# Two more chunks of the input projection beside the latent heads, four instead of six beside the attention units

**Profile.** The page is one execution under the profiler, slowest core; times in us unless marked ns, Lnnn a source line. Parts: engine busy times, 40 slices in busy tenths (PEclk is TensorE's granted clock), DMA queues, the critical chain, the costliest instruction groups (busy, mean ns, idle before and its releaser), DMA issues.

```text
span 2376.8 us, 31224 instructions
## 1 busy us (share of the span) xinstructions
PE 2282.2 (96%) x12660; PEld 1667.1 (70%) x12660; DVE 1250.2 (53%) x2164; ACT 756.5 (32%) x1194; POOL 710.1 (30%) x328
## 2 busy tenths in 40 slices
PE   7988888989999999999999999999999999999999
PEld 3555466744444687678888888888767887888887
DVE  5565566554655616753456766110486336667600
ACT  2345223131111434332343332223544224333311
POOL 2421000020000242234444444444323444444443
PEclk9999899999999999999999999999999999999999
DMA  4243100068999432123332332223212332333322
GB/s 175 71 106 98 47 2 2 2 253 343 420 420 418 160 112 71 50 75 98 98 95 93 97 97 85 93 101 107 80 45 71 98 98 89 98 98 98 98 84 94
DMA packets 78078, 287.52 MB, mean 121 GB/s; under 512 B 6992, under 2 KB 8400, under 8 KB 77296
## 3 DMA queue, kind: packets, MB, share of 16 engines
q1 hardware_dynamic: 74512, 279.27, 33.8%
q0 software_dynamic: 1152, 4.19, 0.4%
q10 hardware_dynamic: 2272, 2.06, 0.3%
HBM read 277.83 MB, written 16.06 MB: 124 GB/s over the span
## 4 chain that ended last, share of the span: by engine, by line
PE 83%; DVE 8%; DMA 3%; issue 3%; ACT 2%; ACTq 0%; SPq 0%; POOL 0%; DVEq 0%; another core or an unknown queue 0%
PE bank L2105 12%; PE bank L2106 12%; PE bank L2107 12%; PE bank L2253 3%; PE bank L2254 3%; PE bank L2255 3%; DMA arena<-in_stream 3%; PE bank L1665 3%; PE bank L1697 2%; DVE arena L479 2%; PE bank L992 2%; PE bank L2090 2%; PE bank L2091 2%; PE bank L2092 2%; DVE arena L485 2%
## 5 line engine op out<-in xcount | busy, mean ns | idle before, releaser
L1840 POOL TENSOR_TENSOR ring_low<-ring,W_high 128x1024 fp32r<-128x1024 f32 x252 | 605.9, 2405 | 1106.2 <-ACT W_high L489 1106.2
L2105 PE MATMUL bank<-H_high,W_high 128*128 128x512 f32 x1408 | 555.0, 394 | 7.9 <-ACT arena L489 5.9
L489 ACT ACTIVATE W_high<-ring 128x1024 fp32r<-128x1024 f32 x264 | 279.8, 1060 | 857.8 <-PE bank L2107 551.7
L2107 PE MATMUL bank<-H_high,ring_low 128*128 128x512 f32 x1408 | 548.3, 389 | 0.0
L2106 PE MATMUL bank<-H_low,W_high 128*128 128x512 f32 x1408 | 548.0, 389 | 0.0
L2105 PEld LDWEIGHTS bank<-H_high,W_high 128*128 128x128 f32 x1408 | 264.3, 188 | 78.0 <-issue 23.2
L2107 PEld LDWEIGHTS bank<-H_high,ring_low 128*128 128x128 f32 x1408 | 264.2, 188 | 55.4
L2106 PEld LDWEIGHTS bank<-H_low,W_high 128*128 128x128 f32 x1408 | 264.4, 188 | 55.2 <-issue 1.9
L479 DVE TENSOR_TENSOR arena<-bank,root 128x512 f32<-128x512 f32 x116 | 79.7, 688 | 293.3 <-PE bank L2107 293.1
L485 DVE SCALAR_TENSOR_TENSOR arena<-arena 128x512 f32<-128x512 f32 (+3 forms) x64 | 118.0, 1844 | 98.9 <-ACT arena L493 98.3
L489 ACT ACTIVATE arena<-bank 128x512 f32<-128x512 f32 (+4 forms) x183 | 78.0, 444 | 271.6 <-PE bank L956 73.7
(11 more groups left out here) (295 smaller groups left out, 3249.6 us busy)
## 6 DMA issues: line engine op xcount, KB each, us to landing
ring<-in_stream SPq DMA_DIRECT2D x288, 512.0 KB, 3.6
arena<-in_stream SPq DMA_DIRECT2D x31, 2048.0 KB, 12.6
arena<-in_stream SPq DMA_DIRECT2D x31, 1024.0 KB, 9.8
sorted_x<-in_zero_row SPq DMA_DIRECT2D x4, 2048.0 KB, 13.0
arena<-sorted_x SPq DMA_DIRECT2D x15, 512.0 KB, 15.6
X<-in_x SPq DMA_DIRECT2D x2, 1024.0 KB, 8.0
ring<-in_stream SPq DMA_DIRECT2D x1, 2048.0 KB, 22.4
out<-X SPq DMA_DIRECT2D x8, 256.0 KB, 7.0
```

The lines of the kernel that those rows point to most:

```text
L489: return S.activation(o, i, f)
L1840: return G.tensor_tensor(ring_low[:, slot, :], ring[:, slot, :], W_high[:, s % 2, :].bitcast(F32), ALU.subtract)
L2105: mm(ps[:, :], wh[:, k, :], H_high[:, k, :], start=k == 0, stop=False)
L2107: i = mm(ps[:, :], wl[:, k, :], H_high[:, k, :], start=False, stop=k == KD - 1)
```

**Starting point.**

- median of 3 runs: 2377.16 us (2375.09 to 2381.49)
- the profiled execution: 2378.72 us, its span 2376.8 us
- TensorE busy in the span: 2282.2 us (96%)
- VectorE, ScalarE, GpSimd busy: 1250.2, 756.5, 710.1 us
- heads 6 and 7, 136.05 to 154.10 us: 18.05 us: TensorE busy 13.27, VectorE 10.85, ScalarE 7.55; granted clock 0.91
- attention, 154.10 to 245.30 us: 91.20 us: TensorE busy 81.91, VectorE 53.12, ScalarE 45.49; granted clock 0.94

**Reference program.**

```python
def hybrid_layer(x, positions, g_mix, w_in, g_cq, w_uq, g_ckv, w_uk, w_uv, g_qn, g_kn, ...):
    h = rms_norm(x, g_mix)
    proj = h @ w_in                       # 512 x 1024 times 1024 x 2208
    c_q = proj[..., :MLA_Q_RANK]
    c_kv = proj[..., MLA_Q_RANK:MLA_Q_RANK + MLA_KV_RANK]
    k_rope = proj[..., MLA_Q_RANK + MLA_KV_RANK:MLA_IN]
    feat = proj[..., MLA_IN:]             # read by the recurrent branch only
    mla_out = rms_norm(mla_group(c_q, c_kv, k_rope, positions, ...), g_mla_out)
    rw_out = rwkv7_group(feat, rw_mu, ...)
    x = x + jnp.concatenate([mla_out, rw_out], axis=-1) @ w_o
    x = x + hier_moe(rms_norm(x, g_ffn), ...)
    return x

def mla_group(...):                       # 8 heads; per head and block of 128 queries:
    ...
    q = rms_norm(q, g_qn)
    k = rms_norm(k, g_kn)
    ...
    scores = jnp.einsum('bqhd,bkhd->bhqk', q[:, q0:kend], k[:, :kend]) * scale
    probs = jax.nn.softmax(jnp.where(causal, scores, -jnp.inf), axis=-1)
    outs.append(jnp.einsum('bhqk,bkhd->bqhd', probs, v[:, :kend]))
```

**Change tried.** The seventh and the eighth head get a chunk each, win12 and win13, in the same two halves as the first six heads. The units keep win14 to win17, in the same three pieces, a new chunk every seven units: pieces stand in units 0 to 2, 7 to 9, 14 to 16 and 21 to 23, where before they stood in units 0 to 2, 5 to 7, 10 to 12, 15 to 17, 20 to 22 and 25 to 27. The job list, from which the banks are dealt out, and ScalarE's copies follow from the same two names. What is computed, and by how many instructions, stays.

```diff
-WIN_BESIDE_HEADS = 6
-WIN_BESIDE_UNITS = {5 * j + i: (12 + j, ks) for j in range(6) for i, ks in enumerate((range(0, 3), range(3, 6), range(6, 8)))}
+WIN_BESIDE_HEADS = 8
+WIN_BESIDE_UNITS = {7 * j + i: (14 + j, ks) for j in range(4) for i, ks in enumerate((range(0, 3), range(3, 6), range(6, 8)))}
```

**Estimate beforehand.** TensorE was taken to bound the kernel where a chunk stands beside other work, elsewhere the chain of norms or softmax. Heads +4.0 us and attention -6.5 us sum to -2.5 us: 2374.5 us predicted, range 2369.5 to 2380 us.

**Outcome.** About level: a run takes 0.35% more time than it did.

The kernel after takes 2387.11 us (median of 8 runs, 2384.04 to 2389.71); the kernel before took 2377.74 us in 8 runs beside them. The ratio is 1.0035, with a 95% interval of 1.0024 to 1.0046: the change makes the kernel slower by 0.35%. The two medians lie 9.4 us apart, a quotient of 1.0039; the ratio is an estimate of its own from the same runs. The profiled execution of after took 2384.04 us, the fastest of the eight, and its span is 2382.1 us against 2376.8 us.

What follows compares the result with a forecast made beforehand.

Steps and rivals of the forecast that it cites:

- With chunks they should take 2 x 11.04 = 22.1 us: Heads: the two heads without a chunk take 18.05 us together; given chunks, this stretch grows by 4.0 us.
- A chunk taken out then saves 3.2 us, and two save 6.5 us: Attention: three units holding a chunk take 7.7 us, three without pieces 4.5 us; bounds for two chunks 4.5 or 8.6 us.
- Idle time that moves may take such a stretch along: Clock, granted at 0.91 in the two idle heads and 0.94 in the attention: moved idle time may move low clock too.
- The slower end: Attention: units without pieces leave TensorE waiting 1.8 us each at lower clock, giving back hardly 2 us; kernel 2380 us.
- Nothing later changes: After the attention: the recurrent branch starts when the last head is through, so the attention's saving reaches the end.

**Why the prediction was wrong.**

The forecast was 2374.5 us, between 2369.5 and 2380 us, and most likely no difference over 0.3%. The kernel takes 2387.1 us, 9.4 us more than before (ratio 1.0035, 1.0024 to 1.0046). A unit is one head and one block of 128 queries in the attention; a piece is one of the three parts of a chunk of the input projection, which TensorE runs beside a unit.

**The main cause is TensorE's clock.** Taking two chunks out of the attention left TensorE waiting in runs of four units without other work. The granted clock fell to its lower level behind these waits, and the scores, the turns of the probabilities and the first matmuls of three pieces ran at it. With short fill matmuls in those waits, and nothing else changed, the kernel took 2377.9 us, 1.4 us more than the kernel before in the runs beside it (ratio 1.0004, 0.9994 to 1.0014): 8.0 of the 9.4 us were gone. The same kind of fill in the kernel before was worth 1.5 us (ratio 0.9991, 0.9978 to 1.0004). The mean granted clock of a run was 0.985 with the change, 0.9905 with the fill and 0.989 before; over the runs of before 0.001 goes with 1.87 us, so by that line 0.004 is 7.5 us. The Trainium skill, "TensorE: Matmul & The Clock Gate", section "What's actually happening", says that the clock gate follows how busy the engine has lately been and knows the levels 1.2 and 2.4 GHz. The trace agrees: after 1.48 busy us in 4, the clock in the next 4 us was 0.56. Not every such wait does it: in the profiled execution with later splits, told next, waits of 1.83 us at 187 and 208 us left the clock at full.

**The second cause is GpSimd.** With the chunks in the heads, two of GpSimd's splits of weights into high and low parts run at 160.7 to 171.4 us, the first over the end of the pieces of units 1 and 2, the second beside units that hold none. There VectorE's scaling of 128 columns took 2.21 us in place of 0.29, and that of 512 columns 2.00 us in place of 0.49, each ending 0.1 and 0.3 us behind GpSimd's subtraction, and TensorE waited 2.87 and 0.88 us at the turns of this stretch. Before the change such collisions were there too, one VectorE instruction taking 2.33 us in place of 0.75, but beside pieces, and TensorE had no wait there. With the splits held back to the products with the values, where VectorE has little to do, the two scalings took 0.29 and 0.49 us again, the four units without pieces here 6.6 us in place of 9.4, the attention of the profiled execution fell from 90.6 to 84.2 us, and the kernel took 2381.5 us, 5.0 us more than before: 4.3 us were gone, though the intervals of the two ratios overlap (1.0024, 1.0012 to 1.0035). At the same mean clock the runs with later splits lie about 4 us below those of the kernel after. The Trainium skill, "SBUF — State Buffer", section "SBUF: two separate sides", says that VectorE and GpSimd share a pair of ports, which one of them holds for a whole instruction when VectorE's instruction runs in a mode with two ports or has two inputs in SBUF. The rows of the scalings agree with it; they show neither the port nor the mode.

Point by point:

- "With chunks they should take 2 x 11.04 = 22.1 us": right. Heads 6 and 7 took 22.08 us for 18.05 us, 4.0 us more.
- "A chunk taken out then saves 3.2 us, and two save 6.5 us": this is the step that failed. It priced a unit without a piece at 1.5 us and three units with pieces at 7.7 us, both from places where the clock was up and no split held TensorE up, and its sum put the clock at nothing. In the profiled execution of after, units 3 to 6 took 2.3 us each and three units with pieces up to 9.4 us, and the attention became 0.6 us shorter in place of 6.5 us.
- The price itself was near the truth for an undisturbed attention. With the fill and the later splits together units 3 to 6 took 1.65 us each, three units with pieces 8.1 and 8.3 us, and the attention 81.5 us at full clock; the attention of the kernel before with the fill took 87.05 us at full clock. The difference, 5.5 us, is what two chunks are worth, against 6.5 forecast. The whole kernel then took 2374.0 us. That this is close to the forecast is luck: it has the fill in it, and the kernel before with the fill alone took 2374.45 us, so that the move by itself is worth nothing that these runs can tell from zero.
- "Idle time that moves may take such a stretch along", said of the clock, named the right mechanism and left it out of the sum. The slower end was put at 2380 us, with a lower clock and waits of 1.8 us a unit in it. It was 7 us too low: units 3 to 6 took 2.3 us each, and the clock was low under the matmuls behind the waits too.
- "Nothing later changes" holds for the work, not for its time: the recurrent branch took 246.6 us after the change and 244.2 us before, in one execution of each, with an unchanged program. In other executions it took 244.3 us (the change with fill) and 246.5 us (the kernel before with fill), so this difference is not put down to the change.

What stays open is where in the typical run the lower clock sits. The profiled executions of before and after have the same mean clock, 0.988, though the medians of their runs differ by 0.004; the after one was the fastest of its eight. They are 5.3 us apart, of which the heads and the attention make 3.4 us. The share of the clock that was not granted, times the length, is 8.2 us in this attention and 5.5 us in that of before, an estimate of 2.7 us for the clock there, less than the fill gives back. That the loss begins with the waits in the attention is shown by the fill, which stands only there; how much of the time is then lost in the attention and how much behind it, no profile here shows. Open too is what the later splits would be worth in the kernel before, which no run has.

Another place for the four chunks was no cure: with a new chunk every five units and a tail of fourteen units without any, the kernel took 2385.1 us, its attention 89.9 us at a granted clock of 0.89.

**What to carry to other kernels.**

Work that fills TensorE's waits can be worth more than the idle time that it fills, because the clock may fall behind such waits: price its removal from the matmuls behind the wait as well, at the lower level. Look up what runs on GpSimd at the new place and time, not only at the engines whose work was moved; here weight splits that pieces had covered came to lie beside a chain that nothing covered. And a few throwaway matmuls in a wait are a quick test of whether the clock is the cause, and here gave most of the loss back.

**What was not expected of the hardware.**

- Fill matmuls that do nothing useful took away 8.0 us of a kernel's time by the medians, 7.4 us by the ratios: 30 of them in seven waits, six of which took 1.65 us together.
- The mean granted clock goes with most of the scatter between runs of the same program (correlation -0.94 over 46 runs, on two chips): from 0.986 to 0.991 of mean granted clock, the medians of the kernel before go from 2382.6 to 2373.2 us.
- VectorE's scaling of 128 columns took 2.21 us beside GpSimd's subtraction and 0.29 us without it, 7.6 times as long, while the reduction of 128 columns of scores out of a bank, at 169.12 us within the second subtraction, kept its usual 0.28 us. In the kernel before, the same kind of collision cost TensorE no wait.
